# Four weight units at a time, chunk by chunk, behind each boundary of a diffusion backbone

## The edit

At each of the three inner boundaries the first four units of the next stage are computed together. TensorE takes chunk 0 of all four units into four banks, then chunk 1 of all four, and so on to chunk 7. Four banks (`LEAD`) and all four weight slots are used, and the fourth unit's preparation moves into the boundary. The fifth unit's preparation, which would have come during the second unit, now follows the end of the first one. The evacuations of the four units read the four banks in order. The first quarter of the second MLP stands outside its loop.

```diff
+        LEAD = (AB[:, 0, :], AB[:, 1, :], SC[:, 0, :], SC[:, 1, :])
+        NEXT = (U_MLP0, U_HY, U_MLP1)
...
 # GpSimd, Hyena stage
-            pool.wait_ge(lo_done, U_HY + AHEAD)
-            for n in range(4):
+            pool.wait_ge(lo_done, U_HY + 4)
+            for n in range(1, 4):
                 hy_prep(n)
...
 # ScalarE
                     A(y[:, j, :], x[:, j, :], ACT.Square).then_inc(sq_done, 1)
+                    if j == 1:
+                        prep(NEXT[b] + AHEAD, 3, 1)
...
-            def quarter(l, q, last=False):
+            def quarter(l, q, first=False, last=False):
                 for j in range(8):
-                    prep(u0 + j + AHEAD, (j + AHEAD) % 4, (j + AHEAD) % 2)
+                    if first and j < 4:
+                        prep(u0 + j + 4, j, j % 2)
+                    elif not first or j > 4:
+                        prep(u0 + j + AHEAD, (j + AHEAD) % 4, (j + AHEAD) % 2)
                     act.wait_ge(unit_done, u0 + j + 1)
...
-                    A(S[:, 8 + j % 2, :], AB[:, j % 2, :], ACT.Relu).then_inc(evac_done, 1)
+                    A(S[:, 8 + j % 2, :], LEAD[j] if first and j < 4 else AB[:, j % 2, :], ACT.Relu).then_inc(evac_done, 1)
...
-                A(UNIT_RAW[n % 2], AB[:, n % 2, :], ACT.Copy).then_inc(evac_done, 1)
+                A(UNIT_RAW[n % 2], LEAD[n] if n < 4 else AB[:, n % 2, :], ACT.Copy).then_inc(evac_done, 1)
...
             for n in range(4):
-                hy_prep(n)
+                if n < 3:
+                    hy_prep(n + 1)
                 hy_unit(n)
...
 # VectorE
+                prep(NEXT[b] + AHEAD, 3, 1)
                 inverse_root(nb + 1, S[:, 9, :], NT)
...                                        (its quarter: the same preparation order as ScalarE's)
 # TensorE
+            def first_units(u0, hi, lo, chunk_ready):
+                for i in range(4):
+                    pe.wait_ge(hi_done, u0 + i + 1)
+                    pe.wait_ge(lo_done, u0 + i + 1)
+                pe.wait_ge(evac_done, u0)
+                for k in range(KC):
+                    chunk_ready(k)
+                    w = slice(k * P, (k + 1) * P)
+                    for i in range(4):
+                        ins = mm3(LEAD[i], whi[:, i, w], wlo[:, i, w], hi[:, k, :], lo[:, k, :], k == 0, k == KC - 1)
+                        if k == KC - 1:
+                            ins.then_inc(unit_done, 1)
...
-            def quarter(l, q):
+            def quarter(l, q, first=False):
-                for j in range(8):
-                    unit(u0 + j, j % 4, AB[:, j % 2, :], hhi, hlo,
-                         (lambda k: pe.wait_ge(h_done, (2 + 2 * l) * KC + k + 1)) if j == 0 else None
-                         ).then_inc(unit_done, 1)
+                if first:
+                    first_units(u0, hhi, hlo, lambda k: pe.wait_ge(h_done, (2 + 2 * l) * KC + k + 1))
+                for j in range(4 if first else 0, 8):
+                    unit(u0 + j, j % 4, AB[:, j % 2, :], hhi, hlo).then_inc(unit_done, 1)
...
-            for n in range(4):
-                hy_unit(n)
+            first_units(U_HY, hhi, hlo, lambda k: pe.wait_ge(h_done, 3 * KC + k + 1))
             def transposes(k):
                 if k:
                     pe.wait_ge(spec_free, 2 * k)
+                else:
+                    pe.wait_ge(evac_done, U_HY + 4)
```

More of the change, by code:

```diff
@@ L849, in _ @@
             boundary(0)
-            quarter(0, 0)
+            quarter(0, 0, first=True)
             with act.Fori(1, QUARTERS) as q:
@@ L943, in _ @@
             boundary(2)
-            with act.Fori(0, QUARTERS - 1) as q:
+            quarter(1, 0, first=True)
+            with act.Fori(1, QUARTERS - 1) as q:
                 quarter(1, q)
@@ L1383, in _ @@
             boundary(2)
-            with dve.Fori(0, QUARTERS - 1) as q:
+            quarter(1, 0, first=True)
+            with dve.Fori(1, QUARTERS - 1) as q:
                 quarter(1, q)
@@ L1589, in _ @@
             boundary(0)
-            with pe.Fori(0, QUARTERS) as q:
+            quarter(0, 0, first=True)
+            with pe.Fori(1, QUARTERS) as q:
                 quarter(0, q)
@@ L1595, in hy_unit @@
                 u = U_HY + n
-                unit(u, u % 4, AB[:, n % 2, :], hhi, hlo,
-                     (lambda k: pe.wait_ge(h_done, 3 * KC + k + 1)) if n == 0 else None).then_inc(unit_done, 1)
-            for n in range(4):
-                hy_unit(n)
+                unit(u, u % 4, AB[:, n % 2, :], hhi, hlo).then_inc(unit_done, 1)
+            first_units(U_HY, hhi, hlo, lambda k: pe.wait_ge(h_done, 3 * KC + k + 1))
             def transposes(k):
```

## What the kernel has to compute

```python
D_MODEL = 1024; BATCH = 1; SEQ = 512; DEPTH = 2; CTX_LEN = 256; D_FF = 4 * D_MODEL

def rmsnorm(x, g):
    xf = x.astype(jnp.float32)
    y = xf * lax.rsqrt(jnp.mean(xf * xf, axis=-1, keepdims=True) + RMS_EPS)
    return (y * g.astype(jnp.float32)).astype(x.dtype)

def modulate(h, shift, scale):
    return h * (1 + scale) + shift

def sq_relu_mlp(h, w1, w2):
    return jnp.square(jax.nn.relu(h @ w1)) @ w2

def mixer_hyena(...):                       # layer 1; layer 0 has mixer_gqa
    u = dwconv_centred(h @ w_in, conv_w, conv_b)     # w_in: 1024 x 3072, three taps along the tokens
    v, x1, x2 = jnp.split(u, HY_ORDER + 1, axis=-1)
    z = x1 * bidir_long_conv(v, filt[:, 0], filt[:, 1], skip[0])
    z = x2 * bidir_long_conv(z, filt[:, 2], filt[:, 3], skip[1])
    return z @ w_out

def sandwich_update(x, y_mix, mod, g, w1, w2):
    x = x + mod[2] * rmsnorm(y_mix, g[1])
    h = modulate(rmsnorm(x, g[2]), mod[3], mod[4])
    return x + mod[5] * rmsnorm(sq_relu_mlp(h, w1, w2), g[3])

for i in range(DEPTH):
    h_l = modulate(rmsnorm(x_lat, norm_g[i, 0]), mod_l[0], mod_l[1])
    ...                                     # y_l from mixer_gqa (i = 0) or mixer_hyena (i = 1)
    x_lat = sandwich_update(x_lat, y_l, mod_l, norm_g[i], mlp_w1[i], mlp_w2[i])
```

## Baseline

| | before |
|---|---|
| time, median of 3 runs | 1663.77 us (1663.76 to 1664.4) |
| span of the profiled execution | 1666.6 us |
| TensorE matmuls busy | 1401.9 us (84%) |
| TensorE weight loads busy | 1110.9 us (67%) |
| VectorE busy | 1022.7 us (61%) |
| ScalarE busy | 655.0 us (39%) |
| GpSimd busy | 460.9 us (28%) |
| DMA | 176.77 MB, mean 106 GB/s |

### Its profile

How to read it: one execution, slowest core, us unless ns; L and a number is a source line. 1 busy time by engine, 2 the same in 40 slices (tenths; PEclk the granted TensorE clock), 3 DMA queues, 4 the chain that set the end, 5 groups by cost and what they waited for, 6 DMA issues and landing times. The chain is left out here.

```text
span 1666.6 us, 17422 instructions
## 1 busy us (share of the span) xinstructions
PE 1401.9 (84%) x6114; PEld 1110.9 (67%) x6114; DVE 1022.7 (61%) x1199; ACT 655.0 (39%) x990; POOL 460.9 (28%) x252
## 2 busy tenths in 40 slices
PE   4777788777868999999977957868885999999995
PEld 1345566677746888888854745757763788888884
DVE  6998677799356545454666678688635533333344
ACT  2324433678435344343424422232332534343440
POOL 1474333566340000000143354345233000000012
PEclk7688999999878999999987968889897999999997
DMA  6443311344233646464521122120121232222321
GB/s 202 167 158 114 126 51 51 123 143 152 76 113 106 200 136 201 131 198 140 174 75 64 51 76 76 51 69 34 63 88 38 76 102 88 101 93 98 98 88 51
DMA packets 47245, 176.77 MB, mean 106 GB/s; under 512 B 5495, under 2 KB 5751, under 8 KB 44696
## 3 DMA queue, kind: packets, MB, share of 16 engines
q1 hardware_dynamic: 45464, 165.61, 29.9%
q0 software_dynamic: 1728, 10.49, 1.8%
HBM read 165.59 MB, written 10.49 MB: 106 GB/s over the span
## 5 line engine op out<-in xcount | busy, mean ns | idle before, releaser
L1396 PE MATMUL bank<-hhi,whi 128*128 128x512 f32 x864 | 349.7, 405 | 38.4 <-DVE hlo L973 22.2
L1397 PE MATMUL bank<-hlo,whi 128*128 128x512 f32 x864 | 341.9, 396 | 0.0
L1398 PE MATMUL bank<-hhi,wlo 128*128 128x512 f32 x864 | 341.5, 395 | 0.0
L1396 PE MATMUL bank<-ghi,whi 128*128 128x512 f32 x576 | 225.4, 391 | 5.8 <-DVE glo L1344 5.8
L564 POOL TENSOR_TENSOR scratch<-scratch 128x512 f32<-128x512 f32 x32 | 37.6, 1174 | 695.3 <-DVE scratch L1246 641.2
L960 DVE TENSOR_TENSOR wlo<-raw,whi 128x1024 fp32r<-128x1024 f32 x144 | 188.0, 1306 | 67.2 <-ACT whi L643 67.2
L1397 PE MATMUL bank<-glo,whi 128*128 128x512 f32 x576 | 225.2, 391 | 0.0
L1398 PE MATMUL bank<-ghi,wlo 128*128 128x512 f32 x576 | 225.0, 391 | 0.0
L1396 PEld LDWEIGHTS bank<-hhi,whi 128*128 128x128 f32 x864 | 165.7, 192 | 87.8 <-issue 38.5
L643 ACT ACTIVATE whi<-raw 128x1024 fp32r<-128x1024 f32 x180 | 188.7, 1052 | 3.6 <-DMA raw<-in_wpack 2.8
L1397 PEld LDWEIGHTS bank<-hlo,whi 128*128 128x128 f32 x864 | 166.1, 192 | 35.6 <-issue 2.5
(11 more groups left out here) (252 smaller groups left out, 2497.6 us busy)
## 6 DMA issues: line engine op xcount, KB each, us to landing
raw<-in_wpack SPq DMA_DIRECT2D x180, 512.0 KB, 3.3
araw<-in_apack SPq DMA_DIRECT2D x40, 512.0 KB, 3.3
amore<-in_apack SPq DMA_DIRECT2D x24, 512.0 KB, 3.3
afirst<-in_apack SPq DMA_DIRECT2D x16, 512.0 KB, 3.4
spectra<-scratch SPq DMA_DIRECT2D x8, 1024.0 KB, 4.4
scratch<-in_apack SPq DMA_DIRECT2D x16, 512.0 KB, 3.3
araw<-spectra POOLq DMA_DIRECT2D x8, 1024.0 KB, 5.2
fs<-in_decay SPq DMA_DIRECT2D x8, 256.0 KB, 4.3
```

The source lines that it names most:

```text
L1396: mm(o, lh, rh, start=first, stop=False)
L1397: mm(o, lh, rl, start=False, stop=False)
L1398: return mm(o, ll, rh, start=False, stop=last)
```

## Measured

Run time went up by 1.5%.

| | before | after |
|---|---|---|
| time, median of 4 runs each, side by side | 1664.09 us (1663.76 to 1665.68) | 1690.51 us (1688.77 to 1695.03) |
| ratio after / before, 95% interval | | 1.0152 (1.0132 to 1.0172) |
| span of the profiled execution | 1666.6 us | 1689.0 us |
| mean granted TensorE clock | 0.907 | 0.901 |
| TensorE matmuls busy | 1401.9 us | 1406.4 us |

What follows compares the result with a forecast made beforehand. TensorE was taken as the bound behind each boundary, the first unit paced partly by operand chunks. Stalls less gains of +6.6, +5.9 and +4.1, about +16.5 us, plus 1.5 for the clock, gave 1682 us, range 1674 to 1689.

Steps and rivals of the forecast that it cites:

- the fifth unit needs three evacuations: Behind each group of four: the fifth unit must wait for three evacuations, the third standing behind the seventh unit's preparation.
- the chunk waits: First units behind each boundary: waits for operand chunks, 0.36 us apiece; removing them gains 1.6 us at each of three boundaries.
- The second MLP: Boundary into the second MLP: TensorE resumes near 5.7 us after the group's end; less the 1.6 gain, +4.1 us.
- The first MLP: Boundary into the first MLP: TensorE resumes 8.2 us after the group's end; less the 1.6 gain, +6.6 us.
- that load also stands behind a VectorE reduction (1.22 us): First MLP: the seventh unit's weight load also waits for a VectorE reduction, moving TensorE's restart from 5.7 to 8.2 us.
- The Hyena stage: Four evacuations and filters run after the group's end; last transposes start near 10.8 us after it; 7.5 - 1.6 = +5.9 us.
- The clock: TensorE behind the stalls: idle stretches of 6 to 8 us may drop its clock; 1.5 us added.
- The strongest way to the other side: At the boundaries: refill and evacuations mostly hide under the last chunk, leaving only three gains of 1.6 us: 1659 us.

## Review

### Why the prediction was right in its direction and too small in its size

**The main cause.** The changed kernel is 26.4 us slower because taking four units together drains the pipeline of weights and evacuations; TensorE's low clock behind the stalls adds about 5 of these us. All four weight slots and four banks come free at nearly the same moment, so ScalarE's work on them stands behind the group and not under it, and TensorE was idle for 9.47, 8.20 and 5.64 us behind the three groups. With only the order on ScalarE changed, so that no evacuation stood behind a preparation that waits for raw weights, the kernel took 1679.0 us and not 1690.5, and the idle time in the two MLPs was 4.31 us each. With only two units together, so that nothing is drained, it took 1659.9 us, 0.2% below the kernel before, and the idle time behind the pair was 0.24 us.

**What the fifth unit waited for.** The prediction took over from the code that the fifth unit needs three evacuations. Its data need only one in the two MLPs. The wait in `unit` (`evac_done` at `u - 1`) suits units that alternate between two banks, but behind a group of four the fifth unit writes the bank of the first one. In the first MLP ScalarE had read that bank at 530.45, and the low part of the fifth unit's weights was ready at 531.30:

```profile
530.07 1.23 DVE L969 TENSOR_TENSOR wlo<-raw,whi 128x1024 fp32r<-128x1024 f32 x1 [15.07 <-ACT whi L645]
```

That is 0.6 us after the group's end, and TensorE went on at 540.32, when the third evacuation was done. In the second MLP it was 0.5 us against 5.8. No run has the wait at one evacuation, so what it would give back is not shown; the units behind the fifth still depend on ScalarE's queue. The last transposes of the Hyena stage need all four units in any case.

**The gain was sized rightly.** The prediction said that grouping saves only the chunk waits, 1.6 us a boundary, because the first dozen matmuls go 0.43 us apart whatever the order. The first group took 24.4 us, where four units had taken 25.9; the other two took 24.6 and 23.8.

**The second MLP was sized rightly.** The prediction let TensorE resume 5.7 us after the group's end; it did so after 5.8 us (about 1333.4 to 1339.18).

**The first MLP was sized too small: 8.2 us forecast, 9.6 measured.** The step that failed is "that load also stands behind a VectorE reduction (1.22 us)". It added 2.5 us and named only these 1.22; on VectorE the load did wait 2.3 us, for the reduction and the step ahead of it (531.30 to 533.64). But the reduction first releases a 512 KB load of the modulation matrix, issued 0.6 us ahead of the weights, and the weights then took 4.2 us and not 3.3. With the weight load put ahead of both, the idle time there was 5.65 us.

**The Hyena stage was sized slightly too small: last transposes at T+10.8 forecast, T+11.8 measured** (938.11 against a group's end, T, at about 926.35). The prediction gave this sum without its terms. In the trace ScalarE stood 2.55 us for raw weights, then evacuated the third unit, and VectorE, idle for 1.32 us by then, ran the last four filter steps one behind the other up to the last transposes. The first of these four lasted 1.61 us and not the 0.75 us of the kernel before. VectorE, then GpSimd in that stretch (two views):

```profile
928.73 2.71 DVE L1291 SCALAR_TENSOR_TENSOR scratch<-es,cols,scratch 128x511 f32<-128x511 f32 x1
931.37 0.74 DVE L1289 SCALAR_TENSOR_TENSOR scratch<-tap,cols,scratch 128x511 f32<-128x511 f32 x1
...
934.21 1.61 DVE L1289 SCALAR_TENSOR_TENSOR scratch<-es,cols,scratch 128x511 f32<-128x511 f32 x1 [1.32 <-ACT scratch L872]
```

```profile
925.79 5.11 POOL L530 TENSOR_TENSOR wlo<-raw,whi 128x1024 fp32r<-128x1024 f32 x2 [32.23 <-ACT whi L645]
932.92 2.35 POOL L530 TENSOR_TENSOR wlo<-raw,whi 128x1024 fp32r<-128x1024 f32 x1 [2.02 <-ACT whi L645]
```

GpSimd prepared a unit's weights beside the slow steps (925.79 to 930.90 and 932.92 to 935.27) and was idle beside the step of 0.74 us. The 0.86 us that the step at 934.21 lost are most of the 1.0 us; the 2.71 us at 928.73 cost nothing here, since VectorE went idle again behind them. With the evacuations ahead of the refills GpSimd was idle when the third unit's first step ran, and it lasted 0.75 us. The Trainium skill, "GPSIMD Engine Reference", section "1. Specifications", says that GpSimd shares its SBUF interfaces with VectorE and that instructions of VectorE with two SBUF inputs contend for them. These rows agree. No run changed this overlap alone.

**The clock was the term that failed most: 1.5 us forecast for all stalls, about 5 us measured.** The prediction argued that idle stretches of 6 to 8 us "may" lower the clock, and added 1.5 us. In both MLP stages the clock fell: behind the 9.47 us of idle time the granted clock was 0.52 for 6 us, and 12 matmuls started 0.43 us apart and not 0.23, which is 2.4 us a stage. With matmuls that nobody reads put into these two stalls, the clock stayed at 1.00, and the two stages were 2.8 and 2.2 us shorter. The row to read it from was there before the change: 6.58 us of idle time stood ahead of each slow start, so stalls of that length in the two MLPs should have been charged in full. Even 4.31 us of idle time, in the run with the evacuations first, were followed by 7 or 8 slow matmuls. Behind the 8.20 us of the Hyena stage the clock was low as well (0.53 from 934.7 to 938.6): the first 12 transposes took 3.08 us, against 1.59 before.

```profile
918.00 1.59 PE L1608 MATMUL bank<-consts,scratch 128*128 128x128 f32 x12
```

The last four transposes waited for VectorE in any case (938.11), so the low clock cost nothing there. The Trainium skill, "TensorE: Matmul & The Clock Gate", section "HAM oscillation — how this bites in real kernels", describes a kernel that pays the slow restart after every wait for data. The trace agrees, with the granted clock of 0.52 behind the 9.47 us.

**The sum.** The forecast terms (6.6, 5.9 and 4.1 us and 1.5 for the clock) make 18.1 us. The corrections (1.4 in the first MLP, 1.0 in the Hyena stage, 0.1 in the second MLP, 3.3 for the clock) bring it to 23.9, which is what the three stages grew by in the two traces. That the two meet so closely is luck: stage by stage the corrected terms give 10.4, 6.9 and 6.6 us where 11.1, 6.4 and 6.3 were measured, and the Hyena stage, which is the same in three of the profiled kernels, lasted from 407.8 to 409.7 us. With 23.9 us the time would have been 1688.0 us, still inside the range. The last 2.5 us between the medians lie in none of the three stages of these traces, and their cause stays open. Of the four corrections only that of the clock is larger than the 1.5 us by which the measured time passed the range's upper end, 1689 us.

**The strongest way to the other side** was that the refill and the evacuations hide under the last chunk. They did not: the first of the four units ends only about 2 us before the last (ScalarE started on it at 528.90, the group ended at 530.7).

### What to carry to other kernels

Grouping units to cover a slow operand also makes them finish together, and whatever works on them behind TensorE then comes as a burst: price the wait from the group's end to the next unit's first matmul, engine by engine and in program order, before counting the gain. Group no more units than leave a slot and a bank free for the next one; two kept the gain here and four lost it many times over (three were not tried). When the order of units changes, work out anew what each counted wait has to ask for: here the fifth unit waited for three evacuations where its data in the MLPs need one. In an engine's program put work that only waits for a DMA behind work that another engine waits for, and charge every idle time of several us on TensorE that dense matmuls follow with the slow restart as well.

### What was not expected of the hardware

- TensorE's clock fell after 4.31 us of idle time just as after 9.47 us: in the run with the evacuations first, 7 or 8 matmuls started about 0.43 us apart behind each of the two stalls. After 0.24 us, and after 0.73 us behind filling matmuls, it did not fall.
- Behind a boundary 7 to 13 matmuls started 0.43 us apart before the clock rose, in executions that did the same work up to there. With two units together, where the first four units took 23.9 us behind one boundary (7 slow matmuls) and 24.8 us behind another (11), this moved them by 0.9 us.
- A filter step of 511 elements on VectorE took up to 2.71 us and not 0.75 while GpSimd subtracted two SBUF tensors beside it. In the kernel before, steps of 0.75 us that overlap with GpSimd's subtraction kept their length (904.11 and 909.58), and GpSimd's took 2.8 us and not 2.4.
